# Two normalized sums taken as x * root + y, with the reciprocal behind the products

**Profiler page.** One profiled execution on the slowest core, in us unless ns is written; L12 is line 12 of the kernel. 1 busy time (PEld: TensorE's weight loads), 2 busy tenths in 40 slices (PEclk: granted clock), 3 DMA queues, 4 the chain that ended last, 5 costly groups with the idle time before them and its releaser, 6 DMA issues.

```text
span 264.8 us, 4844 instructions; the slowest of 8 cores (262.0 to 264.8 us)
## 1 busy us (share of the span) xinstructions
PE 256.7 (97%) x2092; PEld 243.2 (92%) x2092; DVE 81.5 (31%) x180; ACT 67.5 (26%) x134; POOL 27.2 (10%) x44
## 2 busy tenths in 40 slices
PE   7999999998999999999999999999999999999992
PEld 7888888997989889899999999999999999998981
DVE  2689507215543425029023011110000000206154
ACT  3698007304323345332103011110000000004151
POOL 3163000001910000201700000000000000001000
PEclk9999999999999999999999999999999999999998
DMA  6997559997443718999999999999999996000002
GB/s 134 292 343 243 160 157 311 317 329 255 118 143 140 215 59 254 300 306 356 338 316 363 302 293 334 334 347 340 331 333 295 317 335 249 2 0 2 0 0 82
DMA packets 21956, 61.87 MB, mean 234 GB/s; under 512 B 4080, under 2 KB 6512, under 8 KB 21680
## 3 DMA queue, kind: packets, MB, share of 16 engines
q1 hardware_dynamic: 21648, 61.41, 72.5%
q10 hardware_dynamic: 288, 0.16, 0.2%
HBM read 60.30 MB, written 1.26 MB: 233 GB/s over the span
## 4 chain that ended last, share of the span: by engine, by line
PE 89%; DMA 5%; DVE 2%; ACT 2%; issue 1%; POOL 1%; POOLq 0%; SPq 0%; DVEq 0%; ACTq 0%
PE ps L657 33%; PE ps L784 22%; PE ps L442 4%; PE ps L507 4%; PE ps L444 3%; PE ps L443 3%; PE ps L511 3%; PE ps L514 3%; DMA w_raw<-w_stream 3%; PE ps L543 3%; PE ps L569 2%; PE ps L597 2%; PE ps L584 2%; DMA x_raw<-x_t 1%; PE ps L722 1%
## 5 line engine op out<-in xcount | busy, mean ns | idle before, releaser
L657 PE MATMUL ps<-xg,w_raw 128*128 128x132 f32 x512 | 58.0, 277 | 0.2 <-DVE xg L983 0.2
L657 PEld LDWEIGHTS ps<-xg,w_raw 128*128 128x128 f32 x512 | 57.8, 190 | 0.4 <-DVE xg L983 0.4
L784 PE MATMUL ps<-hid,w_raw 128*128 128x132 f32 x512 | 57.8, 276 | 0.0
L784 PEld LDWEIGHTS ps<-hid,w_raw 128*128 128x128 f32 x512 | 57.7, 190 | 0.0
L930 ACT ACTIVATE sq<-ps 128x396 f32<-128x396 f32 (+1 forms) x8 | 3.1, 390 | 60.4 <-PE ps L784 55.4
L1180 DVE SCALAR_TENSOR_TENSOR hr<-ps,rf 128x264 f32<-128x264 f32 x16 | 6.7, 432 | 35.5 <-PE ps L657 35.3
L442 PE MATMUL ps<-xs,w_part 128*128 128x336 f32 x48 | 16.1, 335 | 0.4 <-DVE w_part L980 0.4
L543 PE MATMUL ps<-xg_own,w_raw 128*128 128x132 f32 (+1 forms) x128 | 16.3, 290 | 0.0
L543 PEld LDWEIGHTS ps<-xg_own,w_raw 128*128 128x128 f32 x128 | 16.2, 190 | 0.0
L951 ACT ACTIVATE hid<-hr 128x264 f32<-128x264 f32 x16 | 6.6, 423 | 37.1 <-DVE hr L1180 37.1
L657 PE MATMUL ps<-mix,w_raw 128*128 128x132 f32 x128 | 15.5, 278 | 0.0
(11 more groups left out here) (147 smaller groups left out, 312.0 us busy)
## 6 DMA issues: line engine op xcount, KB each, us to landing
w_raw<-w_stream SPq DMA_DIRECT2D x93, 512.0 KB, 16.2
bias<-bias_p SPq DMA_DIRECT2D x8, 320.0 KB, 3.1
x_raw<-x_t SPq DMA_DIRECT2D x7, 346.0 KB, 10.1
v_raw<-w_stream SPq DMA_DIRECT2D x3, 512.0 KB, 10.0
kc<-cache_k SPq DMA_DIRECT2D x1, 1024.0 KB, 9.7
vc<-cache_v SPq DMA_DIRECT2D x1, 1024.0 KB, 12.8
xa<-x_t SPq DMA_DIRECT2D x1, 528.0 KB, 15.2
v_raw<-w_stream SPq DMA_DIRECT2D x2, 256.0 KB, 5.2
```

The lines of the kernel that those rows point to most:

```text
L657: mm = pe.matmul(out, w[:, k, :], right(k), start=(first and k == ks[0]), stop=(last and k == ks[-1]), skip_group_check=shared)
L784: mm = pe.matmul(out_at(1, m), w[:, k, :], hid[:, f, :], start=(f == 0), stop=(f == FT - 1))
```

**Starting point.**

| What | Value |
|---|---|
| Time, lowest of two runs | 266.57 us |
| Time of the profiled execution | 266.7 us |
| Its span on the slowest core | 264.8 us |
| PE busy | 256.7 us (97%) |
| DVE busy | 81.5 us (31%) |
| POOL busy | 27.2 us (10%) |
| PE share of the chain that ended last | 89% |

**Reference program.**

```python
h = rmsnorm(x, g_mix_pre);  q, k, v, u = split(h @ w_in)       # u feeds the pooling
mix = concat(band_attention(q, k, v), multiscale_pool(u)) @ w_out
x = x + rmsnorm(mix, g_mix_post)
hf = rmsnorm(x, g_ff_pre) @ w_ff1                               # 1024 -> 4096
x = x + rmsnorm(square(relu(hf)) @ w_ff2, g_ff_post)
x = x + rmsnorm(sigmoid(x @ w_ple_gate) * (p @ w_ple), g_ple_post)
```

**Modification.** It does three things. The whole sum becomes x * root + y in `xg`, on DVE, and the reciprocal is taken behind it: the feed-forward's hidden values are divided by the product of the two roots, the gate's first three tiles multiply the unscaled sum and are scaled on their way out of PSUM, and `xa`, for the gate's other tiles, is scaled in two halves. POOL's part in the first tile goes. The pool inputs are copied one bank after the other, and the scores, which wait for a count of one, now wait for the first bank.

```diff
-            opened((0,), W_GATE, lambda m: out_at(2, m), 3, lambda k: xa[:, k, :], x2_put)
+            opened((0,), W_GATE, lambda m: out_at(2, m), 3, lambda k: xg[:, k, :], x2_put)
+            pe.wait_ge(x2_scaled, 2)
...
-                act.activation(sig[g % 2][:, 0:n, :], set_bank(2, g), ACT.Sigmoid).then_inc(gate_sig, 1)
+                if g == 0:
+                    act.wait_ge(gate_scaled, 1)
+                act.activation(sig[g % 2][:, 0:n, :], set_bank(2, g) if g else sig[0][:, :, :], ACT.Sigmoid).then_inc(gate_sig, 1)
...
-            for o0, c0, w in ((WIN, C_KEYS, OWN_P), (0, C_KEYS + OWN_P, WIN), (WIN + OWN_P, 0, WIN + OWN_S)):
-                for b in range(2):
+            for b in range(2):
+                for o0, c0, w in ((WIN, C_KEYS, OWN_P), (0, C_KEYS + OWN_P, WIN), (WIN + OWN_P, 0, WIN + OWN_S)):
                     i = mul(u_ext[:, 2 * b:2 * b + 2, o0:o0 + w],
...
-            i.then_inc(u_put, 1)
-            dve.wait_ge(u_put, 1)
+                i.then_inc(u_put, 1)
+            dve.wait_ge(u_put, 2)
...
-            def normed_sum(n_norm, out, x, y, pieces, done):
...
+            def rooted_sum(i, x, y, done):
+
+                dve.wait_ge(norm_root, 2 * i + 1)
+
+                def times_root(n):
+                    lo, hi = PIECES[n]
+                    mul(xg[:, lo:hi, :], x[:, lo:hi, :], over_tiles(r_root[:, :], hi - lo)).then_inc(rooted, 1)
+
+                def plus_y(n):
+                    lo, hi = PIECES[n]
+                    dve.wait_ge(rooted, len(PIECES) * i + n + 1)
+                    add(xg[:, lo:hi, :], xg[:, lo:hi, :], y[:, lo:hi, :]).then_inc(done, 1)
+
+                times_root(0)
+                plus_y(0)
+                times_root(1)
+                times_root(2)
+                plus_y(1)
+                plus_y(2)
+                times_root(3)
+                times_root(4)
+                plus_y(3)
+                dve.reciprocal(rs[:, :], r_root[:, :]).then_inc(norm_inv, 1)
+                plus_y(4)
+                dve.wait_ge(norm_inv, 2 * i + 1)
...
-            inverse(0, rs, r_root)
-            normed_sum(0, xg, xf, yf, PIECES, g_put)
+            rooted_sum(0, xf, yf, g_put)
...
+            dve.wait_ge(norm_root, 2)
+            mul(rf[:, :], rf[:, :], r_root[:, :]).then_inc(root_product, 1)
+            dve.wait_ge(root_product, 1)
             inverse(1, rf, rf)
...
-            inverse(2, rs, r_root)
-            normed_sum(2, xa, xb, yg, PIECES, x2_put)
+            rooted_sum(1, xb, yg, x2_put)
+            dve.wait_ge(x2_put, len(PIECES))
+            for h in HALVES:
+                mul(xa[:, h, :], xg[:, h, :], over_tiles(rs[:, :], KT // 2)).then_inc(x2_scaled, 1)
             dve.wait_ge(ple_put, 4)
+            lo, hi = SETS[0]
+            dve.wait_ge(w_used, set_end(2, 0))
+            mul(sig[0][:, :, :], set_bank(2, 0), over_tiles(rs[:, :], hi - lo)).then_inc(gate_scaled, 1)
...
-            def first_tile(n, x, y):
-                pool.wait_ge(norm_root, n + 1)
-                mul(x_first_tile[:, :], x[:, 0, :], r_root[:, :]).then_inc(rooted, 1)
-                pool.wait_ge(rooted, n // 2 + 1)
-                add(x_first_tile[:, :], x_first_tile[:, :], y[:, 0, :]).then_inc(first_sum, 1)
```

More of the change, by code:

```diff
@@ L85 @@
 PIECES = ((0, 1), (1, 2), (2, 4), (4, 6), (6, 8))
+HALVES = (slice(0, KT // 2), slice(KT // 2, KT))
 Y_TENSOR, Y_VECTOR = ((4, 6), (6, 8)), ((0, 4),)
@@ L214, in build @@
     r_root = at("r_root", [OWN], ("norm", 0))
-    x_first_tile = at("x_first_tile", [OWN], ("norm", 4 * OWN + 16))
     o_c = 0
@@ L274, in build @@
         post_sq, post_y, post_sum = sem("post_sq"), sem("post_y"), sem("post_sum")
-        rooted, first_sum = sem("rooted"), sem("first_sum")
+        rooted, root_product, x2_scaled, gate_scaled = sem("rooted"), sem("root_product"), sem("x2_scaled"), sem("gate_scaled")
         norm_mm, norm_root, norm_inv = sem("norm_mm"), sem("norm_root"), sem("norm_inv")
@@ L409, in _ @@
                 load(r)
-            sp.wait_ge(u_put, 2)
+            sp.wait_ge(u_put, 3)
             sp.dma_start(pool_p, u_ext[:, :, OWN_P:OWN_P + WIN]).then_inc(u_out, 16)
@@ L1144, in inverse @@
                 dve.wait_ge(norm_inv, n + 1)
-            so_far = 0
-            def normed_sum(n_norm, out, x, y, pieces, done):
[L1150 to L1160, removed]
+            def rooted_sum(i, x, y, done):
[19 more added lines that the diff above has]
+                dve.wait_ge(norm_inv, 2 * i + 1)
             dve.wait_ge(gains_made, 1)
@@ L1236, in _ @@
             pool.wait_ge(qs_put, 2)
-            pool.wait_ge(u_put, 2)
+            pool.wait_ge(u_put, 3)
             pool.wait_ge(inv_in, 16)
@@ L1262, in _ @@
             mul(xf[:, :, :], xa[:, :, :], over_tokens(G_FF, 0, KT)).then_inc(x_gained, 1)
-            def first_tile(n, x, y):
-                pool.wait_ge(norm_root, n + 1)
-                mul(x_first_tile[:, :], x[:, 0, :], r_root[:, :]).then_inc(rooted, 1)
-                pool.wait_ge(rooted, n // 2 + 1)
-                add(x_first_tile[:, :], x_first_tile[:, :], y[:, 0, :]).then_inc(first_sum, 1)
-            pool.wait_ge(x_gained, 1)
-            pool.wait_ge(post_y, 1)
-            first_tile(0, xf, yf)
             pool.wait_ge(post_y, 4)
             pool.wait_ge(norm_inv, 1)
-            halves = (slice(0, KT // 2), slice(KT // 2, KT))
-            for n, h in enumerate(halves):
+            for n, h in enumerate(HALVES):
                 mul(yg[:, h, :], yg[:, h, :], over_tiles(rs[:, :], KT // 2)).then_inc(x1_scaled, 1)
@@ L1279, in _ @@
                 add(xb[:, h, :], xa[:, h, :], yg[:, h, :]).then_inc(x1_put, 1)
-            pool.wait_ge(x1_put, 2)
-            pool.wait_ge(post_y, 5)
-            first_tile(2, xb, yg)
 def layout_tables(core):
```

**Predicted.** TensorE, busy for 97% of the span, was taken to bound the kernel; gaps of 0.49 + 0.43 + 0.33, about 1.2 us, were to close, giving 265.4 us from 266.6, range 264.4 to 266.8.

**After the run.** Change in run time: -0.92%.

The changed kernel takes 0.9908 of the time before, with a 95% interval of 0.9885 to 0.9931: 265.1 us (median) against 267.35 us. Of the 266.6 us that stood before the prediction, 0.92% is 2.45 us, and the interval runs from 1.8 to 3.1 us.

A forecast was written before the change was run, and what follows sets the result against it.

The forecast's parts named there:

- The gap at the gate: Between the embeddings' last weight load and the gate's first load: TensorE's whole 0.49 us gap should close.
- at the feed-forward: Ahead of the first feed-forward: the same exchange closes most of a 0.43 us gap.
- The reason given for these gaps: GpSimd's two operations and VectorE's product ran into the gap; VectorE's product and sum now end about 240.6, before the embeddings.
- The wait ahead of the scores: At the pool inputs: scores wait 0.33 us for six VectorE products; three now suffice, bringing 0.3 to 0.4 us.
- No more than those gaps can be won: Whole kernel: the change acts at three short gaps between TensorE's matmuls, so no more can be won directly.
- VectorE keeps up: Ahead of the gate's fourth tile: VectorE's added work ends at 246.4, before TensorE arrives at 246.5.
- The forecast's worst sum: VectorE ahead of the gate's fourth tile, no overlap: 1.2 + 2.6 + 1.0 + 1.7 = 6.5 us, ending at 246.4.
- The feared way to a slower kernel: Waits of 0.2 us over VectorE's fourteen operations delay the gate's fourth tile 2.8 us: 268.3 us; slower by over 2%: 0.02.
- The sum: Over the three gaps: gains add up as 0.49 + 0.43 + 0.33, about 1.2 us.

**Why the prediction was right, and where it fell short.**

- **The cause.** TensorE, busy for 97% of the span, was idle at a few junctions, and the change closes these. With the sums alone (both norms as x * root + y on VectorE, the reciprocal behind, the pool inputs as before) the mean core was 1.27 us shorter, 261.75 us against 263.02; the idle stretches that went on every core sum to 1.29 us. That is the main cause: of the 1.56 us by which the mean core of the whole change, 261.46 us in its own set of runs, lay below 263.02 it is most, and of the 2.45 us in the ratio about half. With the pool inputs' order alone the mean core was 0.20 us shorter, which is not clear of the noise.
- **The gap at the gate, forecast at 0.49 us, and at the feed-forward, at 0.43: right, a little small.** By the stretch from the first weight load of the embeddings (the two small products that TensorE does while the root is taken) to the first load of the next product, they were 0.57 and 0.51 us. The forecast read idle time from the end of a weight load to the start of the next. But a load is shown 0.19 us long while loads start 0.113 us apart, so the next one could have started about 0.08 us before the last one's end.
- **The reason given for these gaps: right, but only as a whole.** Moving the first tile to VectorE with the reciprocal still ahead made the gate's stretch 2.53 us, against 2.37 before; the reciprocal behind with GpSimd's tile kept made it 2.13; both together 1.80. The forecast also put both of GpSimd's operations into the gap. They ran beside the embeddings, and the last ended at 241.01 us, where the embeddings' loads ended at 240.98; what filled the 0.49 us was VectorE's product of 0.30 us and the hand-overs around it.
- **The wait ahead of the scores, forecast at 0.33 us from the slowest core: about right on average, wrong in kind.** On the cores before it was anything from none to 0.7 us, by when the split of the third key tile's weights ended, which VectorE does ahead of the copies. The stretch fell by 0.38 us in the mean of the profiled runs; with the order alone it fell by 0.28 us, and two cores still waited.
- **"No more than those gaps can be won": missed a term.** The gate's loads had a hole of their own, 0.21 us, where the third piece of the sum came late for three tiles. It is gone as well. The forecast took the three junctions of its rows, and did not check whether the loads behind one were dense.
- **VectorE keeps up: right.** The forecast's worst sum left 0.1 us to spare ahead of the gate's fourth tile. The chain from 239.63 to 244.99 us took 5.4 us in place of 6.5, and 1.0 us was left. The halves that scale the sum took 1.33 us and not the estimated 1.7, and operations with no dependence overlap: a product of one tile and one of two take 0.63 us together, not 0.29 + 0.43. The feared way to a slower kernel, waits of 0.2 us between dependent operations, did not show: the first sum began 0.03 us after its product's end, the scaling 0.10 us after the last sum's. (By the forecast's own terms that way gives 265.4 + 2.8 = 268.2 us, not 268.3.)
- **The sum: 1.2 us forecast, 1.67 us in the stretches, 2.45 us in the ratio.** That the time, 265.1 us, lies so near the forecast 265.4 is in part luck: the gain by the ratio was twice the forecast, but the kernel before stood at 267.35 us in the many runs and at 266.6 in the one the forecast began from. What stays open is the rest of the ratio, about 0.8 us. The time is that of the slowest core, and the cores differ by how late weights land ahead of the scores: behind the scores' first load, every core before needed 199.3 to 199.5 us (198.0 to 198.1 with the change), while whole spans went from 262.0 to 264.8. In the comparison that gave 0.9908 the kernel before took 267.36 us on the mean; in another set of runs it took 266.85, and there its slowest core lay 1.79 us above its mean core, where the whole change's lay 1.41 above. So much of the rest can be spread from run to run. The two parts alone gave ratios of 0.9992 and 0.9961; their product, 0.9953, is less of a gain than 0.9908, but with intervals of about 0.003 either way on each that difference is not clear of the noise either. The whole change on a chip with a lower clock gave 0.9969 (0.9935 to 1.0002). So a gain of about 1.5 us on the mean core at full clock is shown, 1.3 us of it by the sums, and the rest of the ratio is not traced to anything.

**What to carry to other kernels.**

When a bottleneck engine has a small piece of other work to do while a norm is taken, count from the root to the first tile: what doesn't fit behind that work is what can be won. A positive factor that is common to all features of a token can be left out of the first products and put back behind them, which takes the reciprocal off that path; at the gate it brought 0.24 us by itself and 0.57 us together with the first tile's move to VectorE. Read the gaps from the starts of the weight loads, on all cores, and also look for holes in the dense stretch right behind a gap.

**What the runs showed of the hardware.**

- GpSimd and VectorE slowed each other when both ran operations with two inputs in SBUF: 0.56 us in place of 0.46 on GpSimd, and 0.91 in place of 0.63 for a one-tile and a two-tile product on VectorE. Beside VectorE's reciprocal, with one input, GpSimd's product took 0.46. The Trainium skill, "SBUF — State Buffer", section "SBUF: two separate sides", says that a VectorE operation with two SBUF inputs and a GpSimd operation that reads SBUF take turns on shared ports, each for a whole instruction. By that rule VectorE's second product runs after GpSimd's first. The trace agrees in part: GpSimd's ended at 250.76 and VectorE's second product at 251.04, 0.28 us later, where a two-tile product takes 0.43 us with GpSimd idle; so it was held up, though by less than a start behind GpSimd's end would make it.
- The kernel before took 266.9 us on one chip and 278.1 on another (medians), with a mean granted clock of 1.00 and 0.94. The change was worth about 1.5 us on the mean core on the former, as the sum of its parts, and 0.7 on the latter. On the latter the granted clock was 0.81 of the higher level through the embeddings ahead of the feed-forward and 1.00 through those ahead of the gate, with loads 0.135 to 0.138 and 0.113 us apart.
